# Eight late adaLN modulation blocks computed in the convolution stage instead of the decode stage, with the decode loop reordered

## What was changed

The loads and products of modulation blocks 4 to 11 leave the decode loop. The convolution stage loads each into one buffer between two blocks' weights, on the same queue, multiplies it after the first token chunk of a convolution block (blocks 2 to 9), copies the partial sums on ScalarE, and turns them on TensorE after that block's last chunk. The ring now holds only the first 4 blocks and the 32 groups. In the decode, VectorE turns group 0 and most of group 1 while the query chain has it waiting, the query's own key product comes earlier, two small activations are put ahead of the ones that need their tables, and TensorE turns the exponentials between the latent and the rotary part of the scores.

```diff
-LOADS = [("chunk", n) for n in range(FIRST)]
-for _g in range(NGR):
-    LOADS.append(("group", _g))
-    if _g % 3 == 2 and _g // 3 < LATER:
-        LOADS.append(("chunk", FIRST + _g // 3))
+LOADS = [("chunk", n) for n in range(FIRST)] + [("group", g) for g in range(NGR)]
...
-                stored = 0
-                for n in range(FIRST + LATER):
-                    while n >= FIRST and 3 * (n - FIRST) + 1 > GPS * stored + 9:
-                        store(stored)
-                        stored += 1
-                    if n == FIRST:
-                        sp.wait_ge(dve1, V["kr"])
-                        sp.dma_start(io["new_latent_sample"].rearrange("l b s r -> (l b s) r"), lat_s[:]).then_inc(out1, 16)
-                        sp.dma_start(io["new_k_rope_sample"].rearrange("l b s r -> (l b s) r"), kr_s[:]).then_inc(out1, 16)
-                    wait_free(sp, "chunk", n)
-                    sp.dma_start(chunk(n), w_ada[:, :, n * 512:(n + 1) * 512]).then_inc(ada_in[n % FIRST], 16)
-                for s in range(stored, NS):
+                for n in range(FIRST):
+                    sp.dma_start(chunk(n), w_ada[:, :, n * 512:(n + 1) * 512]).then_inc(ada_in[n], 16)
+                sp.wait_ge(dve1, V["kr"])
+                sp.dma_start(io["new_latent_sample"].rearrange("l b s r -> (l b s) r"), lat_s[:]).then_inc(out1, 16)
+                sp.dma_start(io["new_k_rope_sample"].rearrange("l b s r -> (l b s) r"), kr_s[:]).then_inc(out1, 16)
+                for s in range(NS):
...
+                act.wait_ge(ident_ok, 2)
+                act.activation(ready[:, 0:1], ident[0:1, 0:1], ACT.Sqrt)
...
+                act.activation(ready[:, 1:2], ident[0:1, 0:1], ACT.Exp)
...
-                    if chunk_at(t) is not None:
-                        row(chunk_at(t))
...
+                pe.wait_ge(dve1, V["latT"])
+                for k in range(KV):
+                    last = pe.matmul(ps[0:NS, KNEW, :], new_latT[:, k, :], w_uk[:, k, :], start=k == 0, stop=k == KV - 1)
...
+                def score_rotary(g):
+                    s = g // GPS
...
                 for t in range(NGR + 3):
                     if 0 <= t - 3:
                         weigh(t - 3)
-                    if chunk_at(t) is not None:
-                        modulate(chunk_at(t))
                     if 0 <= t - 2 < NGR:
                         add_up(t - 2)
                     if 0 <= t - 1 < NGR:
                         score(t - 1)
-                    if chunk_at(t) is not None:
-                        turn_mod(chunk_at(t))
                     if 0 <= t - 2 < NGR:
                         turn_p(t - 2)
+                    if 0 <= t - 1 < NGR:
+                        score_rotary(t - 1)
...
+                dve.wait_ge(lat_in[0], 16)
+                for c in range(3):
+                    turn_rows(0, c)
...
+                dve.wait_ge(pe1, E["k_new"])
+                turn_rows(0, 3)
+                turn_rotary(0)
+                dve.wait_ge(lat_in[1], 16)
+                for c in range(3):
+                    turn_rows(1, c)
...
-                    if t < NGR:
+                    if 2 <= t < NGR:
                         dve.wait_ge(lat_in[t % RING], 16 * (t // RING + 1))
-                        wait(dve, scored, t - 1)
+                        dve.wait_ge(scored, t - 1)
...
                         dve.tensor_reduce(m4[:, g // GPS % 2, g % GPS:g % GPS + 1], ps[:, SUM, :], AX_X, ALU.min).then_inc(mx_out, 1)
-                    if t < NGR:
+                    if 2 <= t < NGR:
                         turn_rows(t, 2)
+                    if 1 <= t < NGR:
                         turn_rows(t, 3)
-                        dve.wait_ge(kraw_in[t % RING], 16 * (t // RING + 1))
-                        dve.transpose(krT[:, t % 2].rearrange("p i n -> p (i n)"),
-                                      kraw[:, t % RING].rearrange("p i d -> p (i d)")).then_inc(turned, 1)
-                    if chunk_at(t) is not None:
-                        mod(chunk_at(t))
...
+        def late_at(n):
+            return n - 2 if 2 <= n < 2 + LATER else None
...
                 for j in range(2, 2 * NC):
                     load_conv(j)
+                    if j % 2 and late_at(j // 2 + 1) is not None:
+                        i = late_at(j // 2 + 1)
+                        wait(sp, ada_sum, i)
+                        sp.dma_start(chunk, w_ada[:, :, (FIRST + i) * 512:(FIRST + i + 1) * 512]).then_inc(ada_in, 16)
...
+                def modulate(i):
+                    pe.wait_ge(ada_in, 16 * (i + 1))
+                    if i == 0:
+                        pe.wait_ge(c_set, 1)
+                        pe.wait_ge(join.done, 2)
+                    for k in range(KD):
+                        at = 32 * (k % 4)
+                        last = pe.matmul(ps[at:at + 32, XB, :], cT[:, k, :], chunk[:, k, :], start=k < 4, stop=k >= 4)
+                    last.then_inc(ada_sum, 1)
+
+                def turn_mod(i):
+                    pe.wait_ge(row_out, i + 1)
+                    wait(pe, mod_out, i)
+                    for m in range(4):
+                        last = pe.matmul(ps[:, XB + 1, m * 9:m * 9 + 9], mod_part[:, m * P:(m + 1) * P], core.gather4[:],
+                                         start=True, stop=True)
+                    last.then_inc(ada_turned, 1)
+
                 for u in range(1, 3 * NC):
                     convolve(u)
+                    if u % 3 == 0 and late_at(u // 3) is not None:
+                        modulate(late_at(u // 3))
+                    if u % 3 == 2 and late_at(u // 3) is not None:
+                        turn_mod(late_at(u // 3))
...
+                def row(i):
+                    act.wait_ge(ada_sum, i + 1)
+                    wait(act, ada_turned, i)
+                    act.activation(mod_part, ps[:, XB, :], ACT.Copy).then_inc(row_out, 1)
...
+                            if c == 0 and late_at(n) is not None:
+                                row(late_at(n))
+                    elif late_at(n) is not None:
+                        row(late_at(n))
...
+                def mod(i):
+                    n = FIRST + i
+                    dve.wait_ge(ada_turned, i + 1)
+                    dve.tensor_tensor(modT[:, n * 4:n * 4 + 4, :], ps[:, XB + 1, 0:36].rearrange("p (m c) -> p m c", c=9),
+                                      core.bT[:, n * 4:n * 4 + 4].unsqueeze(2).to_broadcast([P, 4, 9]), ALU.add).then_inc(mod_out, 1)
+
                 for n in range(NC):
                     if n + 1 < NC:
                         split_lo(2 * n + 2)
                         split_lo(2 * n + 3)
+                    if late_at(n - 1) is not None:
+                        mod(late_at(n - 1))
```

More of the change, by code:

```diff
@@ L79, in __init__ @@
         self.attn_sT = self.sb("attn_sT", [P, KC, NS])
+        self.cT9 = self.sb("cT9", [P, KD, NS + 1])
+        self.bT = self.sb("bT", [P, 6 * KD])
+        self.gather4 = self.sb("gather4", [P, NS + 1])
     def sb(self, name, shape, dt=F32):
@@ L142, in phase_sample @@
         mod_part = sb("mod_part", [P, 2, 512])
-        gather4 = sb("gather4", [P, NS + 1])
+        gather4 = core.gather4
         gather_half = sb("gather_half", [P, NS + 1])
@@ L150, in phase_sample @@
         cT = sb("cT", [P, KD, 32])
-        bT = sb("bT", [P, 6 * KD])
+        bT = core.bT
         xT = sb("xT_s", [P, KD, NS])
@@ L156, in phase_sample @@
         stat = sb("stat_s", [NS, 6])
+        ready = sb("table_ready", [1, 2])
         cqn = sb("cqn_s", [NS, QR])
@@ L173, in phase_sample @@
         lat_s, kr_s, s_new, q32, zk, idx = S["lat_s"], S["kr_s"], S["s_new"], S["q32"], S["zk"], S["idx"]
-        TILES_AT, PTURN, PO, SUM, MOD = range(4), 4, 5, 6, 7
+        TILES_AT, PTURN, PO, SUM, KNEW = range(4), 4, 5, 6, 7
         c_in, b_in, x_in, wn_in, wq_in, small_in = (sem(n) for n in (
@@ L184, in phase_sample @@
         act1, pe1, dve1, out1 = sem("act1"), sem("pe1"), sem("dve1"), sem("out1")
-        dve1_order, kn_read = sem("dve1_order"), sem("kn_read")
+        dve1_order = sem("dve1_order")
         turned, scored, s_out, summed, weighed, pT_clear = (sem(n) for n in (
@@ L199, in phase_sample @@
         E = {n: i + 1 for i, n in enumerate(["cT", "bxT", "wukT0", "wukT1", "wukT2", "wukT3", "proj_part", "proj",
-                                             "cqT", "latT", "q", "qT", "q_lat", "q_blocks", "k_new"])}
-        V = {n: i + 1 for i, n in enumerate(["bxT", "cT", "wukT", "uT", "mean", "cqn", "lat", "kr",
-                                             "cqT", "latT", "q", "qT", "q_lat"])}
+                                             "cqT", "latT", "q", "k_new", "qT", "q_lat", "q_blocks"])}
+        V = {n: i + 1 for i, n in enumerate(["bxT", "cT", "wukT", "uT", "mean", "cqn", "lat", "cqT",
+                                             "kr", "latT", "q", "qT", "q_lat", "q_set"])}
         SLOTS = NGR + 6
@@ L222, in wait_free @@
```

(122 more changed lines are left out.)

1 line of the change is left out of this document (removed).

## What the kernel has to compute

```python
def run_layer(x, c, pos, conv_prefix, attend, lw):
    mod = (jax.nn.silu(c) @ lw['w_ada'] + lw['b_ada'])[:, None, :]     # 1024 x 6144 weights
    sh_a, sc_a, g_a, sh_f, sc_f, g_f = jnp.split(mod, 6, axis=-1)
    u = x * (1 + sc_a) + sh_a                                          # blocks 0 to 3 of mod
    gb, conv_in, qn, qr, lat, kr = project(u, lw['w_in'], ...)
    conv_out, conv_state = short_conv(conv_prefix, conv_in, gb, lw['conv_w'])
    attn_out = attend(qn, qr, lat, kr)         # decode: softmax over 8192 cached latents (256 + 32 wide)
    a = jnp.concatenate([conv_out, attn_out], axis=-1) @ lw['w_o']
    x = layer_norm(ALPHA * x + (1 + g_a) * a, ...)                     # blocks 4 to 11 from here on
    u = x * (1 + sc_f) + sh_f
    f = (jax.nn.silu(u @ lw['w_gate']) * (u @ lw['w_up'])) @ lw['w_down']
    return layer_norm(ALPHA * x + (1 + g_f) * f, ...), lat, kr, conv_state
```

## Baseline

| | |
|---|---|
| median of 3 runs | 1814.58 us (1814.07 to 1815.48) |
| the profiled execution's span | 1809.5 us |
| TensorE busy | 1599.0 us (88%) |
| VectorE busy | 893.5 us (49%) |
| ScalarE busy | 550.9 us (30%) |
| GpSimd busy | 282.7 us (16%) |
| HBM read and written | 172.06 and 9.94 MB |
| decode loop, first transpose to last weighing | about 78 to 350 us |
| 120 to 160 us: TensorE busy, DMA share, rate | 35.3 of 40 us, 0.97, 386 GB/s |
| convolution blocks, 465 to 590 us | 11.3 us each; TensorE busy without a gap |

### Its profile

One profiled execution on the slowest core, in us unless ns is written; L12 is line 12 of the kernel. 1 busy time (PEld: TensorE's weight loads), 2 busy tenths in 40 slices (PEclk: granted clock), 3 DMA queues, 4 the chain that ended last, 5 costly groups with the idle time before them and its releaser, 6 DMA issues.

```text
span 1809.5 us, 33545 instructions
## 1 busy us (share of the span) xinstructions
PE 1599.0 (88%) x14033; PEld 1445.3 (80%) x14033; DVE 893.5 (49%) x1570; ACT 550.9 (30%) x1046; POOL 282.7 (16%) x247
## 2 busy tenths in 40 slices
PE   4688888679999688888699899999999999999993
PEld 2355555469999667777599899999999999999993
DVE  2486677456533476665426762442442442442446
ACT  1044344333211365565433421111111111111143
POOL 3013344112000122222104400000000000000035
PEclk8699999969999899989799999999999999999996
DMA  9569899242111000000242222112112112112112
GB/s 367 228 269 364 328 373 368 73 129 68 54 47 36 21 15 11 5 16 1 71 129 93 83 72 70 35 35 70 35 35 70 35 35 70 35 35 70 58 54 99
DMA packets 116380, 183.68 MB, mean 102 GB/s; under 512 B 16718, under 2 KB 86294, under 8 KB 112172
## 3 DMA queue, kind: packets, MB, share of 16 engines
q1 hardware_dynamic: 107068, 102.04, 17.3%
q0 software_dynamic: 7424, 75.52, 10.4%
q10 hardware_dynamic: 1776, 4.51, 0.7%
HBM read 172.06 MB, written 9.94 MB: 101 GB/s over the span
## 4 chain that ended last, share of the span: by engine, by line
PE 44%; DVE 4%; ACT 2%; issue 1%; DMA 0%; POOL 0%; POOLq 0%; DVEq 0%; ACTq 0%
PE ps L1925 26%; PE ps L1935 14%; PE ps L1975 4%; DVE wf_hl L2194 0%; DVE ln_y L1699 0%; DVE ln_st L1668 0%; DVE ln_st L1708 0%; PE ps L1651 0%; DVE ln_y L1663 0%; DVE ps L2175 0%; ACT ln_y L1691 0%; DVE ps L2174 0%; DMA wo_raw<-in_w_o 0%; PE ps L1915 0%; ACT L2064 0%
## 5 line engine op out<-in xcount | busy, mean ns | idle before, releaser
L1925 PE MATMUL ps<-mix_conv,wf_hl 128*128 128x384 f32 (+1 forms) x1584 | 271.7, 320 | 0.5 <-DVE mix_attn L2188 0.5
L1925 PE MATMUL ps<-mix_attn,wf_hl 128*128 128x384 f32 (+1 forms) x1584 | 271.0, 320 | 0.0
L1935 PE MATMUL ps<-hid,wd_hl 128*128 128x384 f32 (+1 forms) x1584 | 253.8, 321 | 7.3 <-DVE ln_y L1699 5.4
L1935 PEld LDWEIGHTS ps<-hid,wd_hl 128*128 128x128 f32 x1584 | 251.6, 190 | 8.3 <-DVE ln_y L1699 5.9
L1925 PEld LDWEIGHTS ps<-mix_conv,wf_hl 128*128 128x128 f32 x1584 | 253.3, 188 | 0.8 <-issue 0.8
L1925 PEld LDWEIGHTS ps<-mix_attn,wf_hl 128*128 128x128 f32 x1584 | 253.7, 188 | 0.0
L2206 DVE TENSOR_TENSOR h<-ps,gate 128x384 f32<-128x384 f32 (+1 forms) x66 | 34.0, 516 | 303.1 <-PE ps L1925 288.5
L1723 POOL TENSOR_TENSOR ln_y<-ln_y,ln_g 128x1024 f32<-128x1024 f32 (+3 forms) x18 | 42.5, 2363 | 831.7 <-ACT ln_y L1691 831.7
L2217 DVE TENSOR_TENSOR acc<-ps,acc 128x384 f32<-128x384 f32 (+1 forms) x240 | 123.3, 515 | 95.0 <-PE ps L1935 95.0
L634 DVE STREAM_TRANSPOSE rows_T<-ring 128x1024 f32<-128x1024 f32 x128 | 150.3, 1213 | 31.1 <-DMA ring<-in_cache_latent,idx 28.2
L2068 ACT ACTIVATE hid<-h 128x384 fp32r<-128x384 f32 (+1 forms) x66 | 32.4, 491 | 237.6 <-DVE h L2206 237.6
(11 more groups left out here) (335 smaller groups left out, 2516.7 us busy)
## 6 DMA issues: line engine op xcount, KB each, us to landing
ring<-in_w_ada SPq DMA_DIRECT2D x12, 2048.0 KB, 10.5
wf_raw<-in_w_gate SPq DMA_DIRECT2D x22, 512.0 KB, 3.7
wf_raw<-in_w_up SPq DMA_DIRECT2D x22, 512.0 KB, 4.8
wd_raw<-in_w_down SPq DMA_DIRECT2D x22, 512.0 KB, 5.4
wc_raw<-in_w_in SPq DMA_DIRECT2D x24, 256.0 KB, 3.1
x_nat<-in_x_prompt SPq DMA_DIRECT2D x8, 512.0 KB, 3.9
wo_raw<-in_w_o SPq DMA_DIRECT2D x8, 512.0 KB, 4.4
ln_x<-in_x_prompt SPq DMA_DIRECT2D x8, 512.0 KB, 4.4
```

What stands on the lines that cost most here:

```text
L1925: last = pe.matmul(ps[:, bank, 0:tn], a, x, start=j == 0, stop=j == 3 * KD - 1)
L1935: last = pe.matmul(ps[:, 4 + q % 4, 0:tn], a, x, start=j == 0, stop=j == 5)
```

## Measured

Slower: a run takes 1.9% more time than it did.

| | before | after |
|---|---|---|
| median | 1814.32 us (1812.35 to 1815.48, 4 runs) | 1847.97 us (1845.62 to 1853.22, 4 runs) |
| ratio | | 1.0192, 95% interval 1.017 to 1.0213 |
| span of the profiled execution | 1809.5 us | 1844.4 us |
| decode, to the end of the last merge on VectorE | 355.2 us | 316.5 us |
| from there to the first convolution matmul | 103.3 us | 104.0 us |

The four stages add up to the spans. The decode gave 38.7 us, the convolution stage took 69.8 us more, and the other two took 0.7 and 3.1 us more.

A forecast was written before the change was run, and what follows sets the result against it. In the decode, TensorE was taken as nearly full and the DMA queues at 0.97 of their share. Decode savings of 45 and 11 us, together 56, against about 46 us in the convolution gave 10 us less: 1805 us, range 1784 to 1828.

The forecast's parts named there:

- The chain in the convolution: Convolution stage: one buffer on the weights' queue makes a block about 17 to 18 us against 11.3, costing about 46 us.
- the sum: Convolution block: chunk 7.6 us, weight halves 1.3 later, split, row copy, turn, token chunk about 4.2, product: 17 to 18 us.
- The decode's slots: Decode loop: 31 slots without modulation blocks take 6.7 us each, so 252.8 us become 208, 45 us less.
- The shorter way into the loop: Before the decode loop: most of VectorE's turning of two groups moves into its idle time, about 11 us less.
- The way to a slower time: Convolution chunks land after 10.5 us, adding 20 us, while decode slots stay at 7 us: about 1834 us; slower had chance 0.30.

## Looking back

### Why the prediction was wrong

The main cause of the loss is the order on one DMA queue in the convolution stage. The queue may load the next modulation chunk only after the product that used the last one, and the weights of the next convolution block were issued behind that chunk. So each block ran through one chain: product, chunk and weights (9.3 us from the product until the second half could be split, in the block that was read), split, row copy, turn, first token chunk, product. From the turn behind the first such block to the turn behind the seventh, six rounds of that chain took 21.0 us each, where a block took 11.31 us. The stage went from 138.8 to 208.7 us, and the decode gave back only 38.7 us. With nothing changed but the order, so that a block's weights are issued one block earlier, a block takes 14.25 us, the stage 162.4 us, and the kernel 1801.0 us, 0.64% faster than before the change instead of 1.92% slower.

- **The chain in the convolution was seen, and its price was too small.** The prediction said 17 to 18 us a block and 46 us for the stage; 21.0 us and 69.8 us were measured. Its loads were right: the chunk was put at 7.6 us and took 7.6 us (median), and the second weight half was put at 8.9 us, against 9.3 us until its split. The failed step is the sum's silent assumption of TensorE at full clock. TensorE stood still for 3.1 to 4.8 us before seven of the eight turns (26.3 us in all), and behind each of these gaps its clock was granted at 0.50 to 0.55 (the 1.2 GHz level). There the turn took up to 1.85 us instead of 0.95 and the first token chunk 6.0 to 7.1 us instead of 4.45. That is 2.7 us a block, most of what was missing from the sum: without it the round would have taken 18.3 us (an estimate, 21.0 less 2.7). It lies on the chain, since the next modulation chunk is issued only after the product behind that token chunk. The Trainium skill, "TensorE: Matmul & The Clock Gate", section "What's actually happening", says that the clock has these two levels and follows how busy the engine has lately been; the rows agree, with 1.00 in the same block where the reordered queue left no gap.
- **The 69.8 us of the stage, shared out:** the moved work at full clock is 2.94 us a block, as the reordered queue shows (14.25 less 11.31), 23.5 us for eight; standing still is 26.3 us before the turns; the other 20 us are the slower turns and token chunks behind the gaps, which make 18.9 us by their rows.
- **The decode's slots were put at 6.7 us; they took 7.33.** The failed step is the choice of slots to read from: the last three of the kernel before take 6.78 us, and were taken as slots without modulation blocks. But they are also the ones behind the last gather, as the last two numbers of a stretch of the kernel before show, a DMA share of 0.02 and 4 GB/s, where 120 to 160 us had 0.97 and 386 GB/s:

```profile
330.00:340.00 10.00, 8.61 (x226) 5.17 (x208) 7.12 (x9) 5.57 (x10) 3.58 (x5) 1.00 0.02 4
```

With the eight blocks left out of the kernel before, a slot still takes 6.78 us at the end of the loop, but 7.46 us over the whole of it; out of the changed kernel, 7.40 us. With the gathers shrunk to 32 KB a slot takes 6.14 us. So taking the blocks out does not bring a slot to 6.7 us while the gathers run, and the decode gained 25.6 us in its slots instead of 45.
- **The shorter way into the loop was right:** 11 us were forecast, and the first score minimum came 13.1 us earlier. The new order alone brought 10.0 of them, measured with the blocks left out of both kernels.
- **The way to a slower time was half right.** It was to come from slots of 7 us and from chunks that land after 10.5 us, which was to add 20 us, and gave 1834 us. Slots of 7.33 us bear out the first half. The chunks landed after 7.6 us, and that the lower clock cost about the same, 18.9 us, is chance.

The forecast of 56 us less and 46 us more became 38.7 us less and 69.8 us more, and the other stages took 3.8 us more, so 10 us faster became 34 us slower. Of the 44 us between, the convolution makes 24 and the decode 17.

What slows TensorE during the gathers is not settled. Its idle time has no releaser in the profile, lies in part in the middle of groups of matmuls, and disappears with the gathers. One candidate is the supply of instructions, which moves over the same DMA engines: the profile lists 84 packets with 1.38 MB on an instruction queue. The Trainium skill, "Runtime: NRT & Kernel Launch", section "Instruction fetch mechanics", says that an engine's sequencer fetches its program in blocks over a DMA queue of its own and calls that cost mostly hidden; no run here separates it from other effects of the gathers.

### What to carry to other kernels

When a load has to wait for its buffer, look at what stands behind it on the same queue: a small load needed soon should be issued before it. Add up the whole chain at the clock that the engine will have after the wait, not at the clock that it has now; here gaps of 3.8 us on average cost another 2.7 us each. Before a stretch is taken as the model of a better loop, check that everything which stays in that loop is also running there.

### What the runs showed of the hardware

A TensorE that had worked at 1.00 without a break ran at 0.50 for some microseconds after standing still for 3.5 us; behind seven gaps of 3.1 to 4.8 us a stretch of 3 us showed 0.50 to 0.55, and the first token chunk took 6.0 to 7.1 us instead of 4.45. A 2 MB load issued on an idle queue landed after 7.6 us, and 256 KB right behind it after 8.0 us instead of 3.1 us (medians). With the gathers running, at 316 GB/s and a DMA share of 0.83, a slot of the decode took 7.33 us against 6.14 us with them shrunk, which is 16% off TensorE's pace, although no wait for their data shows among the waits of that stretch.
